# A hybrid S5 and mixture-of-experts layer: the second half's gates from split operands, its read-out ahead of the last router, and routing with identity products and early low halves

## The diff under test

Six things are done. The second half's gate products use split operands: w_out is split in place into a high (float32r) and a low part while the second read-out and the first tile run, z's transposed tile too, and each exact product becomes three float32r ones (`split_vg`). The Toeplitz pieces go through three buffers (a fourth place is used once), so that the loads start earlier. The second read-out is issued right behind the last product of the first half, with the last tile's transposes and router between its pieces. The constants of routing are made during the second half, in another place. The low halves of the first four expert pieces are computed by VectorE in two of its waits instead of by GpSimd. TensorE multiplies the identity by itself 20 times ahead of the last tile's transposes, 70 times behind its router and 50 times ahead of the one-hot products.

```diff
@@ constants and buffers @@
+BUSY = (20, 70, 50)
...
-        tgb = [R6[:, 2048 * j:2048 * (j + 1)] for j in range(2)]
+        woH = [region.own(f"w_out_high{v}", AT[v][0], 8192, F32R) for v in ("R4", "R5")]
+        woL = [region.own(f"w_out_low{v}", AT[v][0], 8192, F32R) for v in ("R1", "R3")]
+        wo = [region.own(f"w_out_{v}", AT[v][0], 8192, F32) for v in ("R1", "R3")]
+        tgb = [R6[:, 0:2048], R6[:, 2048:4096], R7[:, 4096:6144], R2[:, 0:2048]]
+        TG_IN = (0, 1, 2, 0, 1, 2, 0, 1, 3, 0, 1, 0, 2, 1, 0, 2)
...
@@ SyncE, the loads of the second half @@
             gate_tiles(0)
-            sp.wait_ge(s_hnd, 16 * TAU)
-            sp.wait_ge(s_hc, TAU)
+            load_tg(TAU + 3)
             sp.wait_ge(s_lg, TAU)
-            load_tg(1)
+            load_tg(TAU + 4)
+            for i in range(2):
+                load_x2(TAU + i)
+            for n in range(TAU + 5, NT):
+                load_tg(n)
...
@@ GpSimd @@
-            for j in range(EARLY):
-                pool.wait_ge(region.s_pH, j + 1)
-                at = slice(2 * PC * j, 2 * PC * j + PC)
-                nc.gpsimd.tensor_tensor(out=region.wL[:, at], in0=region.raw_piece(j), in1=region.wH[:, at].bitcast(F32),
-                                        op=ALU.subtract).then_inc(region.s_pL, 1)
...
@@ ScalarE @@
+                    if K == 1 and q in (5, 9, 13, 15):
+                        w_high((q - 4) // 4 if q < 15 else 3)
+
+            def w_high(c):
+                if c >= 4:
+                    act.wait_ge(s_y, 32)
+                nc.scalar.activation(wo_k(woH, c), wo_k(wo, c), ACT.Copy).then_inc(s_wsH, 1)
...
+                    if i == TAU:
+                        for c in range(4, DC):
+                            w_high(c)
+                        copy_zT(i + 1)
...
@@ VectorE @@
+            for c in range(3):
+                w_low(c)
+            low_zT(TAU)
+            for c in range(3, DC):
+                w_low(c)
+            low_zT(TAU + 1)
+            for i in range(TAU, NT):
+                gate_tile(i)
+
+
+            def early_low(j):
+                dve.wait_ge(region.s_pH, j + 1)
+                at = slice(2 * PC * j, 2 * PC * j + PC)
+                tt(out=region.wL[:, at], in0=region.raw_piece(j), in1=region.wH[:, at].bitcast(F32),
+                   op=ALU.subtract).then_inc(region.s_pL, 1)
...
             dve.sem_inc(s_rt, 1)
+            early_low(0)
             dve.wait_ge(s_rk, 1)
...
+            for j in range(1, EARLY):
+                early_low(j)
             dve.wait_ge(s_tb, 2)
...
@@ TensorE @@
-                if K == 1:
-                    pe.wait_ge(s_lc, TAU)
-                    pe.wait_ge(s_g1, 2 * TAU)
                 for b in range(8):
-                    pe.wait_ge(s_tg[b % 2], 48 * (4 * K + b // 2 + 1))
+                    n = 8 * K + b
+                    if n == TAU:
+                        pe.wait_ge(s_g1, 2 * TAU - 1)
+                    if n == TAU + 1:
+                        pe.wait_ge(s_lc, TAU - 1)
+                    if n == TAU + 2:
+                        transpose_hn(TAU - 1)
+                    if n == TAU + 3:
+                        router(TAU - 1)
+                    j = TG_IN[n]
+                    pe.wait_ge(s_tg[j], 48 * (TG_IN[:n].count(j) + 1))
...
+            def split_vg(i, nh, k):
+
+                if k == 0:
+                    pe.wait_ge(s_zl, i - TAU + 1)
+                    pe.wait_ge(s_g1, 2 * (i - 1) + nh + 1)
+                if i == TAU:
+                    pe.wait_ge(s_wsL, k + 1)
+                    pe.wait_ge(s_lc, TAU)
+                kk = slice(P * k, P * k + P)
+                for vg in range(2):
+                    out = UP[nh][:, BK * vg:BK * vg + BK]
+                    f = slice(D * vg + BK * nh, D * vg + BK * nh + BK)
+                    nc.tensor.matmul(out, zH[i % 2][:, kk], wo_k(woH, k)[:, f], start=(k == 0), stop=False)
+                    nc.tensor.matmul(out, zH[i % 2][:, kk], wo_k(woL, k)[:, f], start=False, stop=False)
+                    last = nc.tensor.matmul(out, zL(i)[:, kk], wo_k(woH, k)[:, f], start=False, stop=(k == DC - 1))
+                if k == DC - 1:
+                    last.then_inc(s_vg, 1)
...
+            def keep_busy(count):
+
+                for _ in range(count):
+                    nc.tensor.matmul(UP[1][:, 0:P], ident[:, :], ident[:, :], start=True, stop=True)
...
-                transpose_hn(t0 + TAU - 1)
-                router(t0 + TAU - 1)
-
-
+            pe.wait_ge(s_g1, 2 * NT)
+            keep_busy(BUSY[0])
+            transpose_hn(NT - 1)
+            router(NT - 1)
+
+
+            keep_busy(BUSY[1])
             pe.wait_ge(s_rt, 4)
...
             nc.tensor.matmul(AX2[1][:, 2 * P:2 * P + NE], ones[0:NE, :], rt_dg[0:NE, :], start=True, stop=True).then_inc(s_on, 1)
+            keep_busy(BUSY[2])
             for i in range(NT):
```

More of the change, by code:

```diff
@@ L89, in build_mixer @@
         xn = [R7[:, 2048 + 1024 * j:3072 + 1024 * j] for j in range(2)]
-        hT = [R7[:, 4096 + 1024 * j:5120 + 1024 * j] for j in range(2)]
+        hT = [region.own(f"hT{j}", AT["R7"][0] + 4096 + D * j, D, F32) for j in range(2)]
         wb = [R6[:, 1024 * j:1024 * (j + 1)] for j in range(2)]
         wbK = [wb, xn]
-        tgb = [R6[:, 2048 * j:2048 * (j + 1)] for j in range(2)]
-        sg = R6[:, 0:1024]
-        hn2 = R6[:, 1024:2048]
-        hn2T = R6[:, 2048:3072]
+        woH = [region.own(f"w_out_high{v}", AT[v][0], 8192, F32R) for v in ("R4", "R5")]
+        woL = [region.own(f"w_out_low{v}", AT[v][0], 8192, F32R) for v in ("R1", "R3")]
+        wo = [region.own(f"w_out_{v}", AT[v][0], 8192, F32) for v in ("R1", "R3")]
+        zH = [region.own(f"zT_high{j}", AT["R7"][0] + 4096 + D * j, D, F32R) for j in range(2)]
+        zL0 = region.own("zT_low_first", AT["R6"][0] + 2048, D, F32R)
+        zL1 = [region.own(f"zT_low{j}", AT["R2"][0] + D * j, D, F32R) for j in range(2)]
+        zL = lambda i: zL0 if i == TAU else zL1[(i - TAU - 1) % 2]
+        wo_k = lambda t, k: t[k // 4][:, 2048 * (k % 4):2048 * (k % 4) + 2048]
+        tgb = [R6[:, 0:2048], R6[:, 2048:4096], R7[:, 4096:6144], R2[:, 0:2048]]
+        TG_IN = (0, 1, 2, 0, 1, 2, 0, 1, 3, 0, 1, 0, 2, 1, 0, 2)
+        spare = [R7[:, D * j:D * j + D] for j in (0, 2, 4)]
+        sg_of, hn2_of, hn2T_of = ([R6[:, D * j:D * j + D]] * (TAU - 1) + [spare[j]] + [R6[:, D * j:D * j + D]] * TAU
+                                  for j in range(3))
         gB = R6[:, 3072:4096]
@@ L138, in rv @@
                 n *= d
+            if at[0] < 5120 and at[0] + n > 4096:
+                at[0] = 5120
             v = R2[:, at[0]:at[0] + n]
@@ L143, in rv @@
                                **{c: d for c, d in zip(names, shape)}) if len(shape) > 1 else v
+        consts = R2[:, 4096:5120]
         rt_og, rt_d = rv(NT, GR), rv(NT, GR)
@@ L164, in build_mixer @@
         assert at[0] <= 8192 and NBT < P
[L165 to L177, removed]
+        tri, ones = consts[:, 0:P], consts[:, P:2 * P]
+        ioi = consts[:, 256:256 + P].bitcast(I32)
+        iof = consts[:, 384:384 + P]
+        tid = consts[:, 512:512 + 2 * NT].bitcast(I32)
+        spread = consts[:, 544:544 + NE].bitcast(I32)
+        zi = consts[:, 580:580 + NBT].bitcast(I32)
+        pi = consts[:, 660:661].bitcast(I32)
+        pf = consts[:, 670:671]
+        zf = consts[:, 680:680 + NBT]
+        free = consts[:, 760:760 + NBT]
+        tidf, lof, hif = (consts[:, 840 + 40 * v:840 + 40 * v + 2 * NT].rearrange("p (i j) -> p i j", j=2) for v in range(3))
         ohP = R5[:, 0:2 * NT * P].rearrange("p (i j m) -> p i j m", i=NT, j=2)
@@ L225, in build_mixer @@
         s_scd = sem("scan_done")
-        s_tg = [sem(f"TG_loaded{j}") for j in range(2)]
+        s_tg = [sem(f"TG_loaded{j}") for j in range(4)]
         s_y = sem("y_product")
@@ L232, in build_mixer @@
         s_zc = sem("zT_ready")
+        s_zl = sem("zT_split")
+        s_wsH = sem("w_out_high_ready")
+        s_wsL = sem("w_out_split")
         s_vg = sem("vg_product")
@@ L317, in load_wo, with load_tg @@
             def load_wo(c):
[L318 to L331, removed]
+                sp.wait_ge(s_y, 4 * c + 4)
+                sp.dma_start(wo_k(wo, 4 + c), wo_v[:, 4 + c, :]).then_inc(s_wo2[c], 16)
+            def load_tg(n):
+                j = TG_IN[n]
+                if j in TG_IN[:n]:
+                    sp.wait_ge(s_y, 2 * (n - 1 - TG_IN[:n][::-1].index(j)) + 2)
+                t, b = tgb[j], n % 8
+                sp.dma_start(t[:, 0:1024], T_v[b]).then_inc(s_tg[j], 16)
+                sp.dma_start(t[:, 1024:1536], G_v[b, 0]).then_inc(s_tg[j], 16)
+                sp.dma_start(t[:, 1536:2048], G_v[b, 1]).then_inc(s_tg[j], 16)
             load_w(0, range(8))
@@ L347, in _ @@
             sp.wait_ge(s_scd, 1)
+            sp.wait_ge(s_sq, NT)
             load_tg(0)
+            load_tg(1)
+            sp.wait_ge(s_mm, NT)
+            load_tg(2)
```

(120 more changed lines are left out.)

17 lines of the change are left out of this document (9 added, 8 removed).

## What the kernel has to compute

```python
def reference(x, ...):
    h = x
    hn = rmsnorm(h, ln_mix)
    h = h + s5_mixer(hn, ...)
    h = h + hier_moe(rmsnorm(h, ln_ffn), w_group, w_expert, w1, w3, w2)
    return rmsnorm(h, ln_final)

def s5_mixer(h, ...):
    u = h @ w_in                          # 64 groups of 16 channels
    # per group a diagonal complex scan with 64 states: x_t = abar * x_(t-1) + bbar * u_t
    y = Re(c * x) + d_skip * u
    z = gelu(y)
    v, g = split(z @ w_out)               # w_out: 1024 x 2048
    return v * sigmoid(g)

def hier_moe(h, ...):
    g_gate, g_idx = top1(softmax(h @ w_group))             # 4 groups
    e_gate, e_local = top2(softmax(expert logits of that group))  # 8 experts each
    # tokens sorted by expert into blocks of 128 rows; per block:
    y = (silu(xb @ w1[e]) * (xb @ w3[e])) @ w2[e]
    # rows added back with their gates
```

## Baseline

| what | value |
|---|---|
| time, median of 3 runs | 2017.51 us (2015.03 to 2017.54) |
| the profiled execution | 2013.15 us, span 2011.0 us |
| TensorE matmuls busy | 1743.4 us, 87% of the span |
| VectorE / ScalarE / GpSimd busy | 1106.6 / 726.1 / 356.2 us |
| exact gate products (`product_vg`) | 1024 matmul instructions, 445.2 us busy |
| mean granted TensorE clock | 0.942 |

### Its profile

How to read it: one execution, slowest core, us unless ns; L and a number is a source line. 1 busy time by engine, 2 the same in 40 slices (tenths; PEclk the granted TensorE clock), 3 DMA queues, 4 the chain that set the end, 5 groups by cost and what they waited for, 6 DMA issues and landing times. The chain is left out here.

```text
span 2011.0 us, 29018 instructions
## 1 busy us (share of the span) xinstructions
PE 1743.4 (87%) x7608; PEld 1193.6 (59%) x7609; DVE 1106.6 (55%) x1454; ACT 726.1 (36%) x804; POOL 356.2 (18%) x409
## 2 busy tenths in 40 slices
PE   6997998799999699999138999999999999999900
PEld 3446545745544655455136888888788788888700
DVE  5944884255655000110655667667666666667738
ACT  3233321311111111111205555656655555555612
POOL 2110110000000000000311223232232323223225
PEclk9999999999999799999558999999999999999955
DMA  8116504710110510110416777787776777777687
GB/s 246 37 43 199 121 14 164 253 64 35 59 64 32 186 55 32 63 62 23 147 58 217 271 276 286 269 285 261 282 281 237 267 271 267 263 285 274 239 325 315
DMA packets 152422, 358.27 MB, mean 178 GB/s; under 512 B 24750, under 2 KB 33022, under 8 KB 151328
## 3 DMA queue, kind: packets, MB, share of 16 engines
q1 hardware_dynamic: 136048, 314.38, 44.8%
q0 software_dynamic: 13872, 34.26, 4.9%
q10 hardware_dynamic: 2448, 8.91, 1.1%
HBM read 308.99 MB, written 64.23 MB: 186 GB/s over the span
## 5 line engine op out<-in xcount | busy, mean ns | idle before, releaser
L1544 DVE TENSOR_TENSOR split<-raw,split (+1 forms) x188 | 430.4, 2290 | 181.8 <-ACT split L1452 170.8
L1157 PE MATMUL UP<-arena 128*128 128x512 f32 x1024 | 445.2, 593 | 3.3 <-ACT arena L564 3.3
L1452 ACT ACTIVATE split<-raw (+1 forms) x188 | 360.5, 1919 | 176.9 <-PEq L58 56.9
L1157 PEld LDWEIGHTS UP<-arena 128*128 128x128 f32 x1024 | 192.1, 190 | 233.6 <-issue 229.6
L1655 PE MATMUL H<-split,xH 128*128 x736 | 298.5, 406 | 8.4 <-DVE split L1544 6.3
L1657 PE MATMUL H<-split,xL 128*128 x736 | 288.6, 392 | 0.0
L1656 PE MATMUL H<-split,xH 128*128 x736 | 287.4, 390 | 0.0
L1006 PE MATMUL UP<-arena 128*128 128x512 f32 x512 | 224.2, 596 | 0.0
L831 DVE SCALAR_TENSOR_TENSOR arena<-arena,UP 128x512 f32<-128x512 f32 x32 | 22.0, 688 | 317.4 <-ACT arena L554 315.7
L1006 PEld LDWEIGHTS UP<-arena 128*128 128x128 f32 x512 | 96.9, 192 | 116.5 <-issue 116.5
L418 POOL TENSOR_SCALAR stats<-stats 128x1 f32<-128x1 f32 x32 | 13.8, 431 | 856.3 <-ACT arena L559 603.8
(11 more groups left out here) (271 smaller groups left out, 1937.8 us busy)
## 6 DMA issues: line engine op xcount, KB each, us to landing
raw<-in_moe_w SPq DMA_DIRECT2D x384, 512.0 KB, 5.0
arena<-in_x SPq DMA_DIRECT2D x32, 512.0 KB, 4.3
arena<-y_d SPq DMA_DIRECT2D x32, 512.0 KB, 18.9
arena<-W_d SPq DMA_DIRECT2D x16, 512.0 KB, 3.4
arena<-T_d SPq DMA_DIRECT2D x16, 512.0 KB, 3.7
arena<-G_d SPq DMA_DIRECT2D x32, 256.0 KB, 4.2
h_d<-arena SPq DMA_DIRECT2D x16, 512.0 KB, 2.9
hn_d<-arena SPq DMA_DIRECT2D x16, 512.0 KB, 2.6
```

The source lines that it names most:

```text
L1157: last = nc.tensor.matmul(UP[nh][:, BK * vg:BK * vg + BK], hT[i % 2][:, P * k:P * k + P], w[:, D * vg + BK * nh:D * vg + BK * nh + BK], st ...
L1452: nc.scalar.activation(out, region.raw_piece(NPC * e + j), ACT.Copy).then_inc(s_pH, 1)
L1544: sub = lambda out, a, h: nc.vector.tensor_tensor(out=out, in0=a, in1=h.bitcast(F32), op=ALU.subtract)
```

## Timing with the edit

Run time went down by 4.7%.

The changed kernel takes 1922.45 us (median of 4 runs, 1917.40 to 1927.63) against 2017.53 us before (also a median of 4 runs): 95.1 us less, a ratio of 0.9531 with a 95% interval of 0.9505 to 0.9558. The forecast was 1930 us, with a range of 1915 to 1946. The profiled execution of the changed kernel took 1927.63 us (span 1925.9), the profiled one of before 2013.15 us (span 2011.0).

The account below looks back on a forecast made before the run. The prediction took TensorE to bound the gates. Its terms, 48 - 4 + 15 + 4 + 16 + 8 = 87 us saved, gave 1930 us, range 1915 to 1946.

Parts of the forecast that it names:

- The second half's gates: Second half's gate products: split triples cut a tile from 27.8 to 21.8 us, saving 48 us over eight tiles.
- the start of the first tile: Second half's gates: 4 us charged for the first tile's late operands and the gap behind it.
- The second read-out: Between the halves' gate products: early issue and three buffers shrink 60.8 us to about 46, a gain of 15.
- the sum of 33 us of work, 3 of the last tile and some 10 for the rest: Second read-out: eight Toeplitz steps need 33 us, last tile's transposes and router 3, about 46 us in all.
- The first read-out: First half's read-out: gains likewise from early issue and three buffers, 4 us.
- Routing, the low halves moved from GpSimd to VectorE's waits: Routing: eight small VectorE multiplies take 19.32 us beside GpSimd's low halves; moving those to VectorE saves 16 us.
- Routing, the clock: Routing: clock 1.0 instead of 0.5 halves the 13.92 us one-hot product, shortens rank and router products; 8 us net.
- The step on the rank product: Routing: ranks come while identity products end, 50 nearly filling the wait, so rank products shorten; within the 8 us.
- The feared case: Triples cost two exact passes, splitting is exposed, slow identities delay the one-hot product: 2030 us; chance of slower 0.02.

## Review

### Why the prediction was right in its total, and which steps missed

The main cause of the 95 us is the pace of the gate products. Before, an exact product of 512 columns was two instructions of 0.435 us; now it is three float32r ones of 0.227 us, and a tile of the second half takes 25.36 us instead of 30.96. The distance from one z transpose to the next shows it, first in the kernel before and then in the changed one:

```profile
765.30 1.07 PE L1142 MATMUL TP<-ident,arena 128*128 128x128 f32 x8
...
796.26 1.07 PE L1142 MATMUL TP<-ident,arena 128*128 128x128 f32 x8
```

```profile
737.41 1.07 PE L1234 MATMUL TP<-ident,arena 128*128 128x128 f32 x8
...
762.76 1.07 PE L1234 MATMUL TP<-ident,arena 128*128 128x128 f32 x8
```

With one exact product of the high halves in place of each triple, and all splitting work, waits and order left as they are, a tile took 30.94 us, and the kernel 1968.7 instead of 1922.3 us: 46 of the 95 us hang on this. The Trainium skill (FP8 and Floating Point Precision, TensorE Precision Notes) says that true FP32 takes four passes through the array; the trace roughly agrees, as 0.87 us for an exact product is 3.8 times the 0.227 us of one float32r product.

**The second half's gates (forecast: 48 us from the pace, less 4 us for the start of the first tile).** Right in mechanism, 2 us too much. The stage is 41.9 us shorter in the profiled executions. The forecast had 6.0 us a tile, and 5.6 were measured, so the pace gave 44.8 us and not 48. Most of the 2.9 us between 44.8 and 41.9 goes to the first tile. There the splitting work is not what costs: the products never wait between chunks of w_out. But TensorE sat idle for 2.92 us ahead of them, and they then ran at a granted clock of 0.50 for 5.3 us:

```profile
692.70:698.00 5.30, 5.29 (x13) 4.14 (x14) 5.30 (x3) 5.30 (x4) 0.00 (x0) 0.50 0.00 0
698.00:712.00 14.00, 14.00 (x64) 11.58 (x63) 5.61 (x3) 0.54 (x1) 0.00 (x0) 0.99 0.01 1
```

(Windows of the changed kernel: length, busy time and count of TensorE's products, of its weight loads, VectorE, ScalarE and GpSimd, then the granted clock.) Thirteen products at 0.43 instead of 0.23 us cost 2.6 us.

**The second read-out (forecast: the stretch shrinks from 60.8 to 46 us, a gain of 15).** Missed by half: it gained 6.9 us. The step that failed is the sum of 33 us of work, 3 of the last tile and some 10 for the rest. The work was that, though the prediction calls the row of 2.05 us a quarter of a step; it is half of one, and sixteen such halves make the 33 us. Starting early did save the wait and the cold start. What was undersized is the rest, 19 us instead of 10: waits for pieces of 4.99, 1.65 and 3.75 us, two restarts on a slow clock, 3.7 us together, and 5.2 us from the last step to the first split product. The third piece could only be asked for at 644.83 us, since its place holds the gain of the last tile's normalisation until then; it shares the queues with the fourth, and TensorE waits until 652.58. The next pieces are asked for from 660.71 us on, behind the last router, in a burst of 4 MB in which two x tiles go ahead of the sixth piece. With the x tiles moved behind the pieces, the wait of 3.75 us ahead of the sixth vanished, but the total did not change measurably (1920.5 against 1922.3 us), and without the identity products, a change that does not touch the loads, that wait was 0.70 us with the x tiles ahead. How much of the missing 8 us each wait holds, and what the x tiles cost, stays open.

**The first read-out (forecast: it "gains likewise", 4 us).** Missed by ten: the first half ended 14.1 us earlier. Of these, 2.9 us stand ahead of the read-out already, where the kernels with the same first half differ by 3.7 us from one execution to another. Counted from the last transposes ahead of the read-out, the first half's last product ended after 316.1 us before, 305.0 us in the changed kernel and 303.8 to 305.4 us in five others with its first half: a gain of 11 us. The prediction counted the wait ahead of the read-out, and not that the first pieces were asked for only behind 4 MB of w_out, at 326.03 us instead of 315.72, and that TensorE waited between pieces. The first row of the read-out, before and after:

```profile
342.08 3.75 PE L1119 MATMUL AX<-arena 128*128 128x128 f32 x16 [4.24 <-DMA arena<-G_d]
```

```profile
335.67 2.02 PE L1209 MATMUL AX<-arena 128*128 128x128 f32 x16 [0.73 <-DVE arena L782]
```

Before, TensorE then waited 6.3 us more between pieces; after, 1.4 us. With w_out put first again, the first pieces asked for behind it and three buffers kept, the wait (4.18 us) and the slow start came back, and the same count was 310.3 us: 5 to 7 us more than in the kernels with the first half of the changed one. The rest, some 6 us, remained gained; there the waits between pieces stayed at 0.81 us in all. That the third buffer does this is read from the traces and was not tried alone.

**Routing, the low halves moved from GpSimd to VectorE's waits (forecast: 16 us).** Right: eight multiplies took 19.32 us beside four large subtractions of GpSimd (18.13 us), and 2.58 us without them, 16.7 us less. With the subtractions back on GpSimd alone the multiplies took 19.34 us and the kernel 1940.2 instead of 1922.3 us. The eight were not slowed evenly. Four took 0.29 us each, two that started ahead of GpSimd's work and two behind it, and the other four took about 4.5 us each, one beside each subtraction, as the first pair in the kernel before shows:

```profile
982.54 4.62 POOL L452 TENSOR_TENSOR split<-raw,split 128x2048 fp32r<-128x2048 f32 x1 [19.74 <-ACT split L602]
982.81 4.51 DVE L908 TENSOR_TENSOR arena<-arena 128x128 f32<-128x128 f32 x1
```

The Trainium skill (SBUF — State Buffer, Who interferes with whom) states that a VectorE instruction with two SBUF inputs contends with a GpSimd instruction that reads SBUF; both kinds of operation are of that form here, and the trace agrees.

**Routing, the clock (forecast: identity products keep it at 1.0 for the router, rank and one-hot products, 8 us net).** Right for the router and the one-hot products and nearly in size. Without the identity products the last transposes took 1.94 us (1.09 with them), the router product 3.63 (1.98), the one-hot product 13.92 (7.29), and the kernel 1930.5 us, 8.1 us more. The step on the rank product missed: the ranks were to come while the identity products end, but these ended 2.87 us too early, the granted clock over the rank product was 0.60, and its first row took 2.07 us, as before (2.08). In the run with one exact product for each triple the gap happened to be 1.25 us, the granted clock over the rank product was 1.00, and that row took 1.12 us. In the profiled executions the stage shows 7.0 us besides the multiplies (23.75 less 16.7). Part of the gain is lost behind the one-hot product: TensorE's wait for the experts' first rows grew from 16.56 to 19.38 us, and 2.3 of these 2.8 us are VectorE's three low halves, which keep it from reading the finished tables.

**Why the total came out.** In part by luck: the steps that missed cancel. The first half gained 10 us more than forecast, the second read-out gained 8 less, the gates 2 less, and the experts took 1.5 us more. That leaves 85 us between the profiled executions, where 87 was forecast. The other 10 of the measured 95 us are the distance of the two profiled executions from their medians, and no stage was found that holds them; the repeated changed kernel, with the kernel before on the same chip, showed 90.4 us (1922.34 against 2012.73). The early issue of the second read-out and the third buffer were not undone alone, so their shares are read from traces.

The feared case, triples that cost what exact products do, did not occur. The busy means of the page could suggest it: in the expert stage of the kernel before, the three products of a triple have means of 0.41, 0.39 and 0.39 us, 1.19 together, and two instructions of 0.593 us of an exact product make the same. These means count overlapped time; the distance between starts is the price, 0.227 us against 0.43.

### What to carry to other kernels

Take the price of back-to-back products from the distance between their starts or from a window's length over its count, never from the mean duration of one. When small VectorE operations with two inputs in SBUF take many times what their neighbours take, look for a large GpSimd operation beside them, and put that work into one of VectorE's waits that is long enough for it. Ahead of a stage that waits for loads, look at when its first piece is asked for and at what was put into the queues before it, and check when the place of each later piece comes free: in the second read-out here, the third piece could not be asked for early, whatever the number of buffers.

### What the runs showed that was not expected

- The one-hot products, 64 of them back to back in 13.92 us, ran at a granted clock of 0.50 throughout, in the kernel before and again without the identity products, while the same products took 7.29 us at a granted clock of 1.00 behind 100 identity instructions (13.23 us). In a window over them in the kernel before, TensorE is busy throughout:

```profile
1029.00:1043.00 14.00, 14.00 (x65) 13.81 (x66) 3.40 (x4) 0.00 (x0) 0.00 (x0) 0.50 0.00 1
```

- A gap of 2.92 us, with 1.17 us of idle time and a short transpose before it, was followed by 5.3 us at half clock; gaps of 1.1 to 1.2 us elsewhere, as ahead of each half's first gate product in the kernel before, were not. Ahead of the rank product, a gap of 2.87 us was followed by the slow clock and one of 1.25 us was not.
- Runs of one kernel differed by more than most of the effects of this study: the changed kernel took 1917.4 to 1927.6 us, the kernel before 2009.2 to 2020.8 us. Of this, 2 to 3 us are seen at the end of the first half, part of it ahead of the first read-out already, and as much in the second read-out; where the rest lies was not found.
